# A hybrid encoder block on one core: padded score operands, a fused row maximum, one scaling for eight heads, and another split of the eight token tiles into groups

## The chip, the cores and the metric

The kernel runs on one core of one Trainium2 chip, as one launch, in float32 throughout. The metric is the device time of that launch in microseconds (us). One profiled execution gives the trace; further executions without a profile give the times.

## The reference

One layer over 1024 tokens of width 1024: two attention branches side by side, gated and projected, then a retrieval feed-forward part, then a norm.

```python
n = rmsnorm(h, g_mix); z = n @ w_in          # q, k, v of A and B, gates of A and B
A: 8 query heads, 2 key/value heads of 64, q and k normalised and rotated, softmax over all 1024 keys
B: 8 query heads, 2 key/value heads, keys within 128 positions, relative bias, sink logit in the softmax
h = h + (sigmoid(gA) * (A @ P_A) + sigmoid(gB) * (B @ P_B)) @ W_out
xn = rmsnorm(h, g_ffn)
# per token and each of 8 retrieval heads: two top-16 lists over 128 keys, top 16 of their 256 sums
a = sum_d xn[d] * peer_u[e, d]               # e: one of 16384 experts, 128 chosen per token
h = h + sum_e gate_e * gelu(a_e) * peer_v[e]
y = rmsnorm(h, g_final)
```

## The kernel before

The tokens are eight tiles of 128. They go through the front of the layer in four groups, SIZES = [1, 2, 2, 3] tiles (L30). The front of a group is five stages: queries (L723), attention, gating (L823), project_out with the residual and the norm, and retrieve (the key lists and, per tile, the numbers of the 128 experts of each token). Keys and values of all tiles are made once, before group 0.

The experts are handled in two ways. The tiles of all groups but the last (SLOTTED = 5) are "slotted": slot n of a tile takes the n-th expert of each of its 128 tokens. GpSimd gathers 128 rows of peer_u and, LAG = 20 slots later, 128 rows of peer_v (L1556; 0.5 MB each, rings of five buffers). VectorE makes the dot product (dot, L1475) and later the weighted sum into hcur (add_row, L1490). With 128 slots per tile that is 640 slots. The tiles of the last group (DENSE = 3) are "dense": VectorE and TensorE build a matrix of gate values over all 16384 experts (gate_matrix, L898, 96 batches of four tokens, staged through DRAM), and then 128 blocks of 128 experts are loaded whole (0.5 MB of peer_u and 0.5 MB of peer_v each, load_block). For a block TensorE makes scores_of_block (L907: eight matmuls with 128 x DT operands, DT = 128 * DENSE) and rows_of_block (L916: 2 * DENSE matmuls of 512 columns), ScalarE a Gelu of it (L1127) and VectorE the product with the gates (L1468).

Order: every engine runs its own program. merge (L188) interleaves the steps of a front, or of the dense part, with slots; how many slots go ahead of each step is written down before anything runs, by schedule (L160). It holds, for each kind of step, TensorE's time p, VectorE's time d and the megabytes (front_steps L138, dense_steps L150), stretches all of them by one factor lam, and gives a step of length w = lam * max(p, 1.15 d) the smaller of (w - d) / 2.6 and (0.39 w - mb) / 1.05 slots. lam is searched so that the slots of all stages come to 128 * SLOTTED. Each engine takes its queue strictly in that order.

Attention of a group runs kind 0 (A, global, all 1024 keys), then kind 1 (B, windowed, two or three key tiles), and in each for every tile eight heads; one head of one tile is a step a. In a step: scores (L750) multiplies the 64 rows of a head of qxT with the same 64 rows of kaT or kbT; maxes (L1249) on VectorE makes the row maximum (L1254 for A; for B L1264 scales and adds the bias and L1267 takes the maximum) and its negative; exps (L1006) on ScalarE makes the exponentials and their sums; prob_t (L772) transposes them, prob_copy (L1022) copies them back, values (L786) multiplies with the values. outputs (L1270) on VectorE forms 1/sum (L1276, L1278) and scales the 64 columns of that head into otok (L1282). After eight heads out_t (L800) transposes otok and out_copy (L1033) stores oT. The query operands are written by ScalarE in queries (L987): B at L998, A at L1003, two heads (128 rows) in one copy.

Weights come as 1 MB chunks in a ring of four buffers (load_weights L487), again for every group. gwide holds nT and mixT (L252); mixT serves as the gated sum, later as the retrieval's sub-keys skT (L296); qxT serves as query operand, later as the transposed normed tile.

## Time and profile before

| | us |
|---|---|
| median of 3 runs | 3769.96 |
| lowest and highest | 3729.92, 3793.68 |
| profiled execution, whole | 3775.36 |
| its span | 3773.5 |
| mean granted clock of TensorE over the span | 0.844 of full |

The profiled execution is 0.1% above the median. Its span is the time from the first to the last recorded event, and 2 us lie outside it. All durations come from that one execution. In the rows, PE is TensorE, PEld its weight loads, DVE VectorE, ACT ScalarE, POOL GpSimd, SPq the queue of the engine that issues most DMAs; PEclk is the granted clock as a part of 2.4 GHz.

### The profile page before, as it was taken

The numbers are of one execution on the slowest core, as the hardware profiler recorded it, in microseconds if no ns is written. First come the engines' busy times: TensorE is split into PE (matmuls) and PEld (weight loads), VectorE is DVE, ScalarE is ACT, GpSimd is POOL, SyncE is SP. The second block draws the span as 40 slices with busy tenths as digits, with TensorE's granted clock in tenths as the row PEclk, the third lists the DMA queues.
The fourth block names the chain that finished last, engine by engine and source line by source line (L and its number), as shares of the span: only waits on it lengthen the run. The fifth ranks groups of instructions, "written<-read, shape, count | busy, mean of one in ns | idle before, by whom it ended". The sixth has DMA issues, their size and how long they took to land.

```text
span 3773.5 us, 34874 instructions
## 1 busy us (share of the span) xinstructions
PE 3132.7 (83%) x11282; PEld 2066.4 (55%) x11282; DVE 2576.8 (68%) x5432; ACT 611.5 (16%) x1145; POOL 1420.3 (38%) x1284
## 2 busy tenths in 40 slices
PE   7987898773988665998859156899999999999995
PEld 6776566663667553765445045454545545454552
DVE  3226577689687598778879999676666666666614
ACT  2210232011331002332110045100000000000000
POOL 0000244512446314435661100465555555555502
PEclk9678567887569786667979589999999999999998
DMA  5135557964669937657993234999999999999933
GB/s 182 67 113 195 200 192 287 383 225 158 215 226 375 353 124 260 225 191 257 400 401 134 100 145 190 356 409 391 384 387 378 391 362 369 404 378 382 366 123 117
DMA packets 290191, 1018.68 MB, mean 270 GB/s; under 512 B 28963, under 2 KB 69179, under 8 KB 271836
## 3 DMA queue, kind: packets, MB, share of 16 engines
q0 software_dynamic: 184320, 671.17, 48.1%
q1 hardware_dynamic: 105692, 345.30, 24.3%
q8 instruction: 91, 1.49, 0.2%
q14 instruction: 88, 0.72, 0.1%
HBM read 978.60 MB, written 37.75 MB: 269 GB/s over the span
## 4 chain that ended last, share of the span: by engine, by line
PE 56%; DVE 25%; DMA 11%; issue 5%; ACT 1%; SPq 1%; POOL 1%; DVEq 0%; ACTq 0%; POOLq 0%
PE ps L913 16%; PE ps L921 15%; PE ps L796 5%; DVE hcur L1490 4%; PE ps L762 4%; PE ps L833 3%; DMA wbuf<-in_wpk_dram 3%; DMA vbuf<-in_peer_v_dram,idx 2%; DVE ubuf L1475 2%; PE ps L779 2%; DVE arena L1458 2%; DMA wbuf<-in_peer_v_dram 2%; PE ps L850 2%; PE ps L839 2%; PE ps L769 1%
## 5 line engine op out<-in xcount | busy, mean ns | idle before, releaser
L1556 POOL DMA_INDIRECT ubuf<-in_peer_u_dram,idx x640 | 759.1, 1186 | 1914.7 <-DVE a L1475 1378.5
L1490 DVE SCALAR_TENSOR_TENSOR hcur<-vbuf,w,hcur 128x1024 f32<-128x1024 f32 x640 | 823.6, 1287 | 51.2 <-DMA vbuf<-in_peer_v_dram,idx 49.1
L1556 POOL DMA_INDIRECT vbuf<-in_peer_v_dram,idx x640 | 661.0, 1033 | 411.6 <-DVE hcur L1490 216.3
L1475 DVE CUSTOM_DVE_ANT_0 ubuf<-ubuf,xn 128x1024 f32<-128x1024 f32 x640 | 780.3, 1220 | 39.6 <-DMA ubuf<-in_peer_u_dram,idx 38.2
L913 PE MATMUL ps<-qxT,wbuf 128*128 128x384 f32 x1376 | 461.2, 489 | 13.5 <-DMA wbuf<-in_peer_v_dram 12.1
L913 PEld LDWEIGHTS ps<-qxT,wbuf 128*128 128x128 f32 x1376 | 262.6, 191 | 216.4 <-issue 42.2
L921 PE MATMUL ps<-wbuf,arena 128*128 128x512 f32 x780 | 347.7, 596 | 8.1 <-DVE arena L1468 8.1
L796 PE MATMUL ps<-kv,arena 128*128 128x64 f32 x1376 | 268.3, 371 | 6.0 <-DVE arena L1282 4.5
L796 PEld LDWEIGHTS ps<-kv,arena 128*128 128x128 f32 x1376 | 267.3, 292 | 9.5 <-ACT arena L1031 4.3
L874 PE MATMUL ps<-qxT,wbuf 128*128 128x256 f32 (+2 forms) x1024 | 250.1, 402 | 18.6 <-DMA gwide<-in_skt_dram 17.9
L833 PE MATMUL ps<-gwide,wbuf 128*128 128x256 f32 (+2 forms) x1024 | 251.9, 404 | 2.7 <-ACT oT L1036 2.7
L921 PEld LDWEIGHTS ps<-wbuf,arena 128*128 128x128 f32 x780 | 149.1, 191 | 183.0 <-issue 157.9
L913 PE MATMUL ps<-qxT,kv 128*128 128x384 f32 x672 | 228.4, 494 | 11.7 <-DMA kv<-in_peer_v_dram 11.7
L833 PEld LDWEIGHTS ps<-gwide,wbuf 128*128 128x128 f32 x1024 | 191.1, 208 | 56.3 <-ACT oT L1036 4.3
L874 PEld LDWEIGHTS ps<-qxT,wbuf 128*128 128x128 f32 x1024 | 185.0, 204 | 67.4 <-DMA gwide<-in_skt_dram 19.1
L762 PE MATMUL ps<-kv,qxT 64*128 64x512 f32 x256 | 183.2, 899 | 13.4 <-ACT qxT L1003 13.4
L913 PEld LDWEIGHTS ps<-qxT,kv 128*128 128x128 f32 x672 | 129.8, 194 | 112.8 <-issue 23.3
L1127 ACT ACTIVATE arena<-ps 128x384 f32<-128x384 f32 x86 | 42.1, 490 | 857.9 <-PE ps L913 857.9
L850 PE MATMUL ps<-wbuf,gwide 128*128 128x256 f32 x512 | 123.4, 406 | 66.3 <-DMA wbuf<-in_wpk_dram 36.6
L904 PE MATMUL ps<-arena 128*128 128x128 f32 x768 | 121.1, 311 | 64.6 <-DVE arena L1458 64.6
L839 PE MATMUL ps<-oT,wbuf 128*128 128x256 f32 (+2 forms) x512 | 135.9, 414 | 30.1 <-DMA wbuf<-in_wpk_dram 27.7
L1468 DVE TENSOR_TENSOR arena<-arena 128x384 f32<-128x384 f32 x43 | 24.0, 558 | 198.8 <-ACT arena L1127 198.8
(183 smaller groups left out, 3582.5 us busy)
## 6 DMA issues: line engine op xcount, KB each, us to landing
wbuf<-in_wpk_dram SPq DMA_DIRECT2D x114, 1024.0 KB, 8.1
wbuf<-in_ut_dram SPq DMA_DIRECT2D x86, 512.0 KB, 6.8
wbuf<-in_peer_v_dram SPq DMA_DIRECT2D x86, 512.0 KB, 9.3
kv<-in_ut_dram SPq DMA_DIRECT2D x42, 512.0 KB, 6.8
kv<-in_peer_v_dram SPq DMA_DIRECT2D x42, 512.0 KB, 9.0
g_scratch<-kv SPq DMA_DIRECT2D x16, 1024.0 KB, 4.3
gwide<-g_scratch SPq DMA_DIRECT2D x4, 3072.0 KB, 39.9
arena<-g_scratch SPq DMA_DIRECT2D x4, 3072.0 KB, 38.9
```

Source lines behind the costliest of these rows:

```text
L762: ins = pe.matmul(ps[:, 6 * (a % 2) + b, :], q, kaT[hp, b * 512:(b + 1) * 512], start=True, stop=True)
L796: ins = pe.matmul(ps[:, 4 + tile % 2, (n % NH) * HD:(n % NH + 1) * HD], pt[:, (b - lo) * P:(b - lo + 1) * P], vab[:, b, kind * P + half * ...
L833: ins = pe.matmul(o[:, 0:n * P], w[:, k, cols], nT[:, k, 0:n * P], start=k == 0, stop=k == DK - 1)
L839: ins = pe.matmul(o[:, 0:n * P], w[:, 4 * br + k, cols], oT[:, 4 * br + k, 0:n * P], start=k == 0, stop=k == 3)
L850: ins = pe.matmul(o[:, 0:WC], mixT[:, k, tt * P:(tt + 1) * P], w[:, k, :], start=k == 0, stop=k == DK - 1)
L874: ins = pe.matmul(o[:, 0:n * P], w[:, k, (i % 2) * P:(i % 2 + 1) * P], qxT[:, k, 0:n * P], start=k == 0, stop=k == DK - 1)
L904: ins = pe.matmul(o[:, k * P:(k + 1) * P], e2[:, q % 2, k, :], e1[:, q % 2, k, :], start=True, stop=True)
L913: ins = pe.matmul(ps[:, 4 + b % 2, 0:DT], w[:, k, :], qxT[:, k, 0:DT], start=k == 0, stop=k == DK - 1)
L921: ins = pe.matmul(ps[:, DBANK[tt] + j, :], pw[b % 3][:, tt * P:(tt + 1) * P], v[:, j * 512:(j + 1) * 512], start=b == 0, stop=b == NB - 1)
L1475: dve.tensor_tensor_reduce(ubuf[n % NU][:], ubuf[n % NU][:], xn[:, b, :], 1.0, 0.0, ALU.mult, ALU.add, a16[:, n // TOPK % 2, k:k + 1]).the ...
L1490: dve.scalar_tensor_tensor(out=h, in0=vbuf[n % NV][:], scalar=w16[:, n // TOPK % 2, n % TOPK:n % TOPK + 1], in1=h, op0=ALU.mult, op1=ALU.a ...
L1556: pool.indirect_dma_start(rows[n % ring][:], None, table[:, :], bass.IndirectOffsetOnAxis(indices[:, n:n + 1], 0)).then_inc(landed[n % rin ...
```

## The change

SIZES becomes [1, 2, 3, 2]: the group of three now comes third and its experts go by slots (SLOTTED = 6, 768 slots), and two tiles are dense. Each head's query operand has all 128 rows, its own 64 filled and the other 64 zero; A's lie in qxT, B's in mixT (padA, padB). ScalarE writes the zeros at the start of queries and copies each head apart (two_heads). For B one tensor_tensor_reduce adds the bias (which is now divided by the scale beforehand), scales, and takes the maximum. The sums of eight heads are kept in rowsum and inverted together, and one tensor_tensor scales all eight heads of a tile. The waits on s_on change with it, out_t and out_copy move one step later, and the schedule's table has other numbers.

```diff
--- before.py
+++ after.py
@@ -27,7 +27,7 @@
 D = 1024
 DK = D // P
 NT = S // P
-SIZES = [1, 2, 2, 3]
+SIZES = [1, 2, 3, 2]
 GROUPS = len(SIZES)
 FIRST = [sum(SIZES[:g]) for g in range(GROUPS)]
 GT = max(SIZES)
@@ -139,12 +139,12 @@
 
     n = SIZES[g]
     out = [("q", 3.5, 4.0, 1 / n)] * (2 * n) + [("qb", 1.75 * n, 0.1, 0.5)] * NPAIR + [("qt", 0.11 * n + 0.3, 0.0, 0.0)] * NPAIR
-    out += [("scores a", 2.2, 0.93, 0.1)] * (2 * n * NH) + [("scores b", 1.4, 1.0, 0.1)] * (2 * n * NH) + [("end", 1.0, 0.3, 0.0)] * 4
+    out += [("scores a", 2.0, 0.8, 0.1)] * (2 * n * NH) + [("scores b", 0.8, 0.45, 0.1)] * (2 * n * NH) + [("end", 1.0, 0.3, 0.0)] * 4
     out += [("gate", 1.75 * n, 0.0, 0.5), ("branch", 0.88 * n, 0.3 * n, 0.25)] * (2 * DK) + [("wo", 3.5, 0.42, 1 / n)] * (4 * n)
     out += [("norm", 2.0, 3.0, 1.0)] * (n + 1) + [("sk", 1.0, 0.0, 0.0)]
     out += [("key", 0.9 * n, 0.0, 0.25)] * 2 + ([("key", 0.65 * n, 0.9 * n, 0.17)] * 4 + [("pair", 0.65 * n, 1.35 * n, 0.17)] * 2) * NH
     out += [("expert", 0.0, 4.3, 0.0)] * (4 * n)
-    return [(k, 1.3 * p, d, mb) for k, p, d, mb in out]
+    return [(k, 1.2 * p, d, mb) for k, p, d, mb in out]
 
 
 def dense_steps():
@@ -244,12 +244,14 @@
         sinkb = sb("sinkb", [P, NH])
         st = sb("st", [P, 64])
         rinv = sb("rinv", [P, NT])
+        rowsum = sb("rowsum", [P, 2, 2, NH])
         hst = sb("hst", [P, 3, 8])
         a16 = sb("a16", [P, 2, TOPK])
         ga16 = sb("ga16", [P, 2, TOPK])
         w16 = sb("w16", [P, 2, TOPK])
 
         nT, mixT = gwide[:, 0], gwide[:, 1]
+        padA, padB = qxT[:, :, :], mixT
         kaT = kv[:, 0:S]
         kbT = kv[:, S:2 * S]
         vab = kv[:, 2 * S:4 * S].rearrange("p (t n) -> p t n", t=NT)
@@ -749,8 +751,7 @@
 
             def scores(a, kind, tt, j, half, n, g):
                 T = FIRST[g] + tt
-                hp = slice(64 * half, 64 * half + 64)
-                q = qxT[hp, kind * NPAIR + j, tt * P:(tt + 1) * P]
+                q = (padA, padB)[kind][:, 2 * j + half, tt * P:(tt + 1) * P]
                 if kind == 0:
                     if tt == j == half == 0:
                         for b in range(NBK):
@@ -759,14 +760,14 @@
                     elif a - 2 * NH * FIRST[g] >= 2:
                         pe.wait_ge(s_exp, a - 1)
                     for b in range(2):
-                        ins = pe.matmul(ps[:, 6 * (a % 2) + b, :], q, kaT[hp, b * 512:(b + 1) * 512], start=True, stop=True)
+                        ins = pe.matmul(ps[:, 6 * (a % 2) + b, :], q, kaT[:, b * 512:(b + 1) * 512], start=True, stop=True)
                 else:
                     lo, hi = window(T)
                     if tt == 0 and j == 0:
                         pe.wait_ge(s_exp, a - half)
                     else:
                         pe.wait_ge(s_stt, n - 1)
-                    ins = pe.matmul(ps[:, a % 2, 0:(hi - lo + 1) * P], q, kbT[hp, lo * P:(hi + 1) * P], start=True, stop=True)
+                    ins = pe.matmul(ps[:, a % 2, 0:(hi - lo + 1) * P], q, kbT[:, lo * P:(hi + 1) * P], start=True, stop=True)
                 ins.then_inc(s_S, 1)
 
             def prob_t(a, kind, tt, j, half, n, g):
@@ -787,8 +788,6 @@
                 T = FIRST[g] + tt
                 tile = a // NH
                 pe.wait_ge(s_pta, a + 1)
-                if a:
-                    pe.wait_ge(s_on, a)
                 if n % NH == 0 and tile >= 2:
                     pe.wait_ge(s_oT, tile - 1)
                 lo, hi = (0, NT - 1) if kind == 0 else window(T)
@@ -798,7 +797,7 @@
                 ins.then_inc(s_pv, 1)
 
             def out_t(tile):
-                pe.wait_ge(s_on, NH * (tile + 1))
+                pe.wait_ge(s_on, tile + 1)
                 for q in range(4):
                     ins = pe.transpose(ps[:, 4 + tile % 2, q * P:(q + 1) * P], otok[:, tile % 2, q * P:(q + 1) * P], ident[:])
                 ins.then_inc(s_ot, 1)
@@ -813,8 +812,8 @@
                     yield
                     if 1 <= i <= len(steps):
                         prob_t(*steps[i - 1])
-                    if i > 2 and (i - 2) % NH == 0:
-                        out_t(steps[i - 3][0] // NH)
+                    if i > 3 and (i - 3) % NH == 0:
+                        out_t(steps[i - 4][0] // NH)
                     if i >= 2:
                         values(*steps[i - 2])
                     yield
@@ -984,8 +983,20 @@
                     wait_full(act, ("kt", q))
                     freed(act.copy(kaT[:, T * P:(T + 1) * P], bank(("kt", q))[:, 0:P]), ("kt", q))
 
+            def two_heads(pad, j, w, key):
+
+                wait_full(act, key)
+                act.copy(pad[0:64, 2 * j, 0:w], bank(key)[0:64, 0:w])
+                freed(act.copy(pad[64:128, 2 * j + 1, 0:w], bank(key)[64:128, 0:w]), key)
+
             def queries(g):
                 w = SIZES[g] * P
+                if g:
+                    wait_full(act, ("sc", g - 1, 2 * NH - 1))
+                for pad in (padA, padB):
+                    for half in range(2):
+                        rows = slice(64 - 64 * half, 128 - 64 * half)
+                        act.activation(pad[rows, half::2, 0:w], ident[rows, 0:1].unsqueeze(2).to_broadcast([64, NPAIR, w]), ACT.Copy, scale=0.0)
                 for i, key in enumerate(queries_of(g)):
                     n = NT + 2 * FIRST[g] + i
                     wait_full(act, key)
@@ -994,13 +1005,11 @@
                     yield
                 for j in range(NPAIR):
                     key = ("qb", g, j)
-                    wait_full(act, key)
-                    freed(act.copy(qxT[:, NPAIR + j, 0:w], bank(key)[:, 0:w]), key)
+                    two_heads(padB, j, w, key)
                     yield
                 for j in range(NPAIR):
                     key = ("qt", g, j)
-                    wait_full(act, key)
-                    freed(act.copy(qxT[:, j, 0:w], bank(key)[:, 0:w]), key)
+                    two_heads(padA, j, w, key)
                     yield
 
             def exps(a, kind, tt, j, half, n, g):
@@ -1008,7 +1017,10 @@
                 act.wait_ge(s_mx, a + 1)
                 if a - 2 * NH * FIRST[g] >= 2:
                     act.wait_ge(s_T, a - 1)
-                neg, rs = st[:, 24 + a % 4:25 + a % 4], st[:, 28 + a % 4:29 + a % 4]
+                tile, n8 = a // NH, n % NH
+                if n8 == 0 and tile >= 2:
+                    act.wait_ge(s_on, tile - 1)
+                neg, rs = st[:, 24 + a % 4:25 + a % 4], rowsum[:, tile % 2, 0, n8:n8 + 1]
                 if kind == 0:
                     act.activation(pb[:, a % 2, :], ps[:, 6 * (a % 2):6 * (a % 2) + 2, :].rearrange("p b n -> p (b n)"), ACT.Exp, bias=neg, scale=SCALE,
                                    accum_out=rs).then_inc(s_exp, 1)
@@ -1016,7 +1028,7 @@
                     lo, hi = window(T)
                     w = (hi - lo + 1) * P
                     h = half * 4 + j
-                    act.activation(st[:, 32 + a % 4:33 + a % 4], sinkb[:, h:h + 1], ACT.Exp, bias=neg)
+                    act.activation(rowsum[:, tile % 2, 1, n8:n8 + 1], sinkb[:, h:h + 1], ACT.Exp, bias=neg)
                     act.activation(pb[:, a % 2, 0:w], pb[:, a % 2, 0:w], ACT.Exp, bias=neg, accum_out=rs).then_inc(s_exp, 1)
 
             def prob_copy(a, kind, tt, j, half, n, g):
@@ -1044,8 +1056,8 @@
                     yield
                     if 1 <= i <= len(steps):
                         prob_copy(*steps[i - 1])
-                    if i > 2 and (i - 2) % NH == 0:
-                        out_copy(*steps[i - 3])
+                    if i > 3 and (i - 3) % NH == 0:
+                        out_copy(*steps[i - 4])
                     yield
                 out_copy(*steps[-1])
 
@@ -1173,7 +1185,7 @@
             dve.wait_ge(s_const, 16 * NCONST)
             dve.memset(rbs[32:33, :], NEG).then_inc(s_rbs, 1)
             dve.wait_ge(s_rbs, 1)
-            dve.tensor_copy(rbb, rbs.unsqueeze(2).to_broadcast([33, NH, P])).then_inc(s_rbb, 1)
+            dve.tensor_scalar(rbb, rbs.unsqueeze(2).to_broadcast([33, NH, P]), 1 / SCALE, None, ALU.mult).then_inc(s_rbb, 1)
             wait_full(dve, ("vec",))
             freed(dve.tensor_copy(vcol[:], bank(("vec",))[:, 0:24]), ("vec",))
 
@@ -1261,26 +1273,25 @@
                     if n == NH * FIRST[g]:
                         dve.wait_ge(s_bias, 16 * NH * (g + 1))
                     dve.wait_ge(s_T, a - 1)
-                    dve.scalar_tensor_tensor(out=pb[:, a % 2, 0:w], in0=ps[:, a % 2, 0:w], scalar=SCALE, in1=bias[:, h, b0:b0 + w],
-                                             op0=ALU.mult, op1=ALU.add).then_inc(s_stt, 1)
+                    dve.tensor_tensor_reduce(pb[:, a % 2, 0:w], ps[:, a % 2, 0:w], bias[:, h, b0:b0 + w], SCALE, LOW, ALU.add, ALU.max,
+                                             mx).then_inc(s_stt, 1)
                     dve.wait_ge(s_stt, n + 1)
-                    link(dve.tensor_reduce(mx, pb[:, a % 2, 0:w], AX, ALU.max))
                     dve.tensor_scalar(neg, mx, sinkb[:, h:h + 1], -1.0, ALU.max, ALU.mult).then_inc(s_mx, 1)
 
             def outputs(a, kind, tt, j, half, n, g):
-                h = half * 4 + j
+
                 tile = a // NH
-                rs, es = st[:, 28 + a % 4:29 + a % 4], st[:, 32 + a % 4:33 + a % 4]
-                dve.wait_ge(s_exp, a + 1)
+                r, es = rowsum[:, tile % 2, 0, :], rowsum[:, tile % 2, 1, :]
+                dve.wait_ge(s_pv, a + 1)
                 if kind:
-                    link(dve.tensor_tensor(rs, rs, es, ALU.add))
-                ri = st[:, 52 + a % 4:53 + a % 4]
-                link(dve.reciprocal(ri, rs))
-                dve.wait_ge(s_pv, a + 1)
+                    link(dve.tensor_tensor(r, r, es, ALU.add))
+                link(dve.reciprocal(r, r))
                 if tile >= 2:
                     dve.wait_ge(s_ot, tile - 1)
-                dve.tensor_scalar(otok[:, tile % 2, h * HD:(h + 1) * HD], ps[:, 4 + tile % 2, (n % NH) * HD:(n % NH + 1) * HD],
-                                  ri, None, ALU.mult).then_inc(s_on, 1)
+                dve.tensor_tensor(otok[:, tile % 2, :].rearrange("p (half j e) -> p j half e", half=2, j=NPAIR),
+                                  ps[:, 4 + tile % 2, :].rearrange("p (j half e) -> p j half e", half=2, j=NPAIR),
+                                  r.rearrange("p (j half) -> p j half", half=2).unsqueeze(3).to_broadcast([P, NPAIR, 2, HD]),
+                                  ALU.mult).then_inc(s_on, 1)
 
             def attention(g):
                 steps = list(attention_steps(g))
@@ -1288,7 +1299,7 @@
                     if i < len(steps):
                         maxes(*steps[i])
                     yield
-                    if i >= 2:
+                    if i >= 2 and (i - 1) % NH == 0:
                         outputs(*steps[i - 2])
                     yield
 
```

## Rows read from the trace of the kernel before

**Rows 1.** The page: span, busy time of each engine, shares of the chain by engine.
```profile
span 3773.5 us, 34874 instructions
PE 3132.7 (83%) x11282; PEld 2066.4 (55%) x11282; DVE 2576.8 (68%) x5432; ACT 611.5 (16%) x1145; POOL 1420.3 (38%) x1284
...
PE 56%; DVE 25%; DMA 11%; issue 5%; ACT 1%; SPq 1%; POOL 1%; DVEq 0%; ACTq 0%; POOLq 0%
```

**Rows 2.** Windows over the span: length, busy times (instructions), granted clock, DMA share, GB/s.
```profile
0.00:388.00 388.00, 316.14 (x1711) 269.19 (x1712) 142.06 (x465) 77.03 (x192) 0.41 (x5) 0.82 0.38 135
388.00:914.00 526.00, 414.59 (x1631) 324.47 (x1630) 384.31 (x942) 101.90 (x200) 180.44 (x171) 0.73 0.67 240
914.00:944.00 30.00, 11.82 (x43) 7.81 (x41) 26.19 (x54) 7.50 (x21) 12.89 (x12) 0.67 0.97 350
944.00:1058.00 114.00, 106.86 (x419) 75.32 (x418) 83.55 (x136) 37.18 (x51) 53.83 (x50) 0.63 0.70 231
1058.00:1132.00 74.00, 67.32 (x241) 47.69 (x241) 59.04 (x139) 27.86 (x73) 28.59 (x28) 0.58 0.60 205
1132.00:1234.00 102.00, 90.98 (x382) 77.73 (x381) 78.08 (x114) 15.19 (x25) 63.11 (x56) 0.90 0.96 378
1234.00:1303.00 69.00, 39.02 (x164) 32.90 (x163) 35.49 (x53) 7.02 (x13) 26.44 (x24) 0.75 0.98 388
1303.00:1434.00 131.00, 80.81 (x381) 69.70 (x380) 127.42 (x474) 9.82 (x22) 17.49 (x16) 0.84 0.37 122
1434.00:1482.00 48.00, 25.66 (x84) 14.61 (x82) 44.44 (x88) 10.48 (x28) 20.19 (x17) 0.82 0.85 292
1482.00:1645.00 163.00, 155.32 (x642) 111.44 (x643) 123.06 (x204) 57.90 (x80) 80.97 (x76) 0.68 0.73 250
1645.00:1753.00 108.00, 97.77 (x312) 67.30 (x311) 84.58 (x203) 36.76 (x106) 41.43 (x38) 0.52 0.58 187
1753.00:1906.00 153.00, 125.57 (x380) 73.96 (x379) 124.31 (x169) 22.26 (x30) 106.75 (x92) 0.91 0.97 378
1906.00:1989.00 83.00, 56.71 (x239) 45.52 (x238) 59.14 (x85) 9.70 (x19) 44.96 (x41) 0.81 0.98 386
1989.00:2186.00 197.00, 90.95 (x325) 56.80 (x323) 190.26 (x702) 10.29 (x20) 26.14 (x24) 0.73 0.32 106
2186.00:2400.00 214.00, 142.12 (x823) 118.27 (x824) 188.96 (x522) 103.09 (x101) 27.20 (x25) 0.88 0.54 201
2400.00:3720.00 1320.00, 1296.16 (x3496) 667.46 (x3495) 789.64 (x1057) 70.82 (x154) 670.52 (x601) 0.99 0.92 355
3720.00:3773.00 53.00, 14.85 (x35) 6.27 (x33) 36.29 (x37) 6.72 (x14) 18.93 (x15) 0.67 0.53 188
```

**Rows 3.** The same view, two global steps at the lower and two at the full clock.
```profile
964.10:981.90 17.80, 17.80 (x58) 12.48 (x57) 10.48 (x17) 4.43 (x6) 6.53 (x7) 0.50 0.57 178
1556.90:1567.40 10.50, 10.14 (x60) 7.17 (x60) 10.39 (x18) 4.22 (x6) 6.57 (x6) 1.00 0.85 294
```

**Rows 4.** Timeline of VectorE in that second window: start us, us, engine, line, operation.
```profile
1556.98 1.21 DVE L1475 CUSTOM_DVE_ANT_0 ubuf<-ubuf,xn 128x1024 f32<-128x1024 f32 x1
...
1559.32 0.16 DVE L1278 RECIPROCAL st<-st 128x1 f32<-128x1 f32 x1
1559.51 0.28 DVE L1282 TENSOR_SCALAR arena<-ps,st 128x64 f32<-128x64 f32 x1
1559.71 1.22 DVE L1254 TENSOR_REDUCE st<-ps 128x1 f32<-128x1024 f32 x1
```

**Rows 5.** Groups by line and shape: busy us, mean ns of one | idle us before, releaser.
```profile
L1027 ACT COPY arena<-ps 128x1024 f32<-128x1024 f32 x64 | 64.6, 1009 | 99.9 <-PE ps L796 99.8
...
L1267 DVE TENSOR_REDUCE st<-arena 128x1 f32<-128x384 f32 x48 | 26.6, 553 | 1.7
L1264 DVE SCALAR_TENSOR_TENSOR arena<-ps,arena 128x384 f32<-128x384 f32 x48 | 26.5, 553 | 17.2 <-PE ps L769 17.0
...
L1203 DVE TENSOR_TENSOR gwide<-ps,vcol 128x512 f32<-128x512 f32 x16 | 10.4, 684 | 13.3 <-PE ps L693 13.2
```

## The prediction, made before the changed kernel had run

> **What bounds the kernel now.** I read the page first. TensorE is busy for 83% of the span, VectorE for 68%, and TensorE holds 56% of the chain that ended last, VectorE 25%, DMA 11% [rows 1]. An average over so different stages says little, so I cut the span into stages [rows 2]: group 0 (0 to 388), group 1 (388 to 914), then the parts of group 2, with two tiles (queries; A; B; gating; projection and norm; keys and experts, from 914 to 1434), the same six parts of group 3, with three tiles (to 2186), the gate matrix (to 2400), the 128 dense blocks (to 3720) and the tail. GpSimd issues two gathers per slot, so half of its count in a row is the number of slots of that stretch.
>
> The reader is to see four limits there. Queries, keys and experts are VectorE's: 127 of 131 us busy, 190 of 197. Gating, projection and norm are DMA's: share 0.96 to 0.98, at 378 to 388 GB/s. The blocks are TensorE's: 1296 of 1320 us busy, clock 0.99, 10.31 us per block, with DMA already at 0.92. And attention is TensorE's at the wrong clock: busy 107 of 114 us in A, but the granted clock is 0.63 in A and 0.52 to 0.58 in B. Two A steps at 1.2 GHz take 17.8 us with VectorE idle for 7 of them; two at 2.4 GHz take 10.5 us with VectorE busy for 10.4 [rows 3]. So at the full clock a step is VectorE's.
>
> **Price of a slot.** At the full clock VectorE goes from the start of the dot product to the next operation in 1559.32 - 1556.98 = 2.34 us [rows 4]; that is a slot where VectorE binds. It moves 1.05 MB, so where DMA binds it costs 1.05 / 0.384 = 2.73 us, with 384 GB/s as the middle of the saturated rows [rows 2].
>
> **The change, part by part.** The number of slots per stage follows from the schedule's own arithmetic with the new table. Before it is 91, 91, 143 and 315; after 128, 204, 130 and 306 (768). The dense part has 18 of its slots in the gate matrix and 288 in the blocks. A two-tile group gets 10 in the queries, 29 in A, 11 in B with its end, 38 in gating, 15 in projection and norm, 25 in keys and experts; the three-tile group 18, 43, 17, 61, 23 and 42.
>
> *Padding.* It adds no TensorE column. What it can change is the clock. In gating TensorE is busy for 91 of 102 us and has clock 0.90; in A it is busy for more, 107 of 114, and has 0.63 [rows 2]. So being busy does not decide alone. Attention differs by its 64-row scores, its transposes and its 64-column products; only the first changes. Scores are the largest stream of a step, 1024 columns, and I take it that with all rows filled the full clock holds for nearly all of A and most of B. A is then VectorE's: two steps with three slots take 10.5 us, so the rest of one step is (10.5 - 3 x 2.34) / 2 = 1.74 us; the inversion and scaling in it (1559.71 - 1559.32 = 0.39) go, which leaves 1.35.
> A, two tiles: 16 x 1.35 + 29 x 2.34 = 90 us (114 now). Three tiles: 24 x 1.35 + 43 x 2.34 = 133 (163 now). TensorE's 4.45 us per step (half of 8.9 [rows 3]) lie under 5.6.
>
> *B.* Now two passes of 0.55 us each [rows 5] plus the negation and three small operations. The fused one does not appear in the trace; it lies between one pass (0.55) and two (1.11); I take 0.63, one pass and the 0.08 that the dot product pays to read its accumulator, and keep 0.47 x 64 steps = 30 us as the other end. A step is then some 0.85 us, with 4 us at the ends of the stage: 16 x 0.85 + 11 x 2.34 + 4 = 43 us (74 now), three tiles 24 x 0.85 + 17 x 2.34 + 4 = 64 (108 now).
> The one scaling per tile has 512 columns from PSUM, nearest row 0.68 us [rows 5]; with the sum and inversion 1 us x 16 tiles, 0.1 us a step, and inside the rounding. VectorE now waits for a tile's last values product, once in eight steps instead of in each; queued behind it are slots, of which at most one step's worth is late. ScalarE's new wait for the scaling two tiles back is over long before.
>
> *Zeros and split copies.* Per group four operations over 64 rows and 4w elements, two tiles: 1024 elements, 1.0 us each by the copy of that width [rows 5], so 4 us, three tiles 6 us, and the copies of each head pair double. This stands on ScalarE ahead of the copies that VectorE's rotation waits for, and in a stage that VectorE sets, so I count it in full: 4 and 8 us. It would be 0 if slots covered it.
>
> *Queries.* 30 us with 6 slots now; 30 + 4 x 2.34 + 4 = 44. Three tiles: 48 with 8.5 slots; 48 + 9.5 x 2.34 + 8 = 78.
>
> *Gating.* Bytes now 102 x 0.378 = 38.6 MB, of which 28 slots are 29.4; the weights are 9.2. After: (9.2 + 38 x 1.05) / 0.384 = 128 us (102 now). Three tiles: 57.8 - 46 x 1.05 = 9.5; (9.5 + 61 x 1.05) / 0.384 = 191 (153 now).
>
> *Projection and norm.* 69 + 3 x 2.73 = 77; three tiles 83 + 2.5 x 2.73 = 90.
>
> *Keys and experts.* 131 - 8 x 2.34 = 112 without slots; 112 + 25.5 x 2.34 = 172. Three tiles 197 - 12 x 2.34 = 169; 169 + 42 x 2.34 = 267 (197 now).
>
> A two-tile front comes to 44 + 90 + 43 + 128 + 77 + 172 = 554 us (520 and 526 now), the three-tile one to 78 + 133 + 64 + 191 + 90 + 267 = 823 (752 now). Both are longer, for 137 more slots.
>
> *Group 0.* No slots. Eight A steps from 8.9 towards 4.45 would give 36 us; part of the stretch has the full clock already (0.82 over the window), so A and B together give 34, less 4 for zeros: 388 to 358.
>
> *Gate matrix.* 214 - 12.5 x 2.34 = 185 for 96 batches; 64 batches 123, plus 5 for the wait at its end that does not shrink, plus 18 x 2.34 = 42: 170.
>
> *Blocks.* TensorE's work falls by a third, 10.31 to 6.87 us. DMA does not follow: now 1320 x 0.355 = 468.6 MB; less 12.5 slots (13 MB) and a third of the gate reads (6 MB) is 450 MB, and 450 / 0.384 = 1171 us, 9.15 per block. VectorE needs 2.25 x 2.34 + 0.5 = 5.8 of that. So DMA is late next and of the 440 us taken off TensorE only 149 come out.
>
> *Tail.* 53 to 50, one final norm less.
>
> Sum: 358 + 554 + 823 + 554 + 170 + 1171 + 50 = 3680, with the 2 us outside the span 3682, against 3775 for the profiled execution (-2.5%) and 3770 for the median, which is practically the same.
>
> **What the Trainium skill says against it.** The row is the one above: busy in A as in gating, clock 0.63 against 0.90 [rows 2]. The Trainium skill, "TensorE: Matmul & The Clock Gate", Part 1, has the clock follow how busy the engine has been, and its section on LDWEIGHTS says of the row count that it "doesn't matter here". By that rule filling rows changes nothing. The trace does not bear the first half out as the whole story, but cannot exclude that transposes and narrow products hold the clock down. That is rival 1. The skill's "DMA: Bandwidth & Descriptors" gives ~358 GB/s as the HBM limit of a core; over gating and projection the rows have 378 to 388, and the measurement decides. By the page's figure the blocks would be an estimated 450 / 0.358 = 1257 us, 86 more.
>
> **Rivals.**
> 1. *The clock stays (slower).* A keeps its mixture, 114 + 2 (the few fast steps hold more slots) = 116, and B is TensorE's at 1.2 GHz: three eighths of 8.9 is 3.3 us a step, 16 x 3.3 + 5 = 58. Together 174 instead of 133, twice 41; three tiles 166 + 84 = 250 instead of 197, 53; group 0 loses 20 of its gain. 3682 + 82 + 53 + 20 = 3837. For it: transposes and 64-column products stay. Against it: the full clock did hold for stretches of A with half-filled scores, so they are near what is wanted. It decides once the granted clock of A stays under about 0.75. Chance 0.15.
> 2. *The cover is thinner (within 2%).* VectorE would be near full in queries, keys, experts and A, and DMA in gating and blocks, each feeding the other through five buffers and one strict order. If every stage comes out 2 to 3% above its limit, the sum is 3755 to 3790; I take 3765. For it: rows 2 show 0.92 of DMA in the blocks, not 1. Against it: gating held 0.96 to 0.98 already. Chance 0.20.
> 3. *TensorE's clock falls in the blocks (slower).* With 6.87 us of work in 9.15, TensorE idles in each block. In projection, busy 0.57, the clock was 0.75 [rows 2]. At 0.75 the work takes 9.2 us and the two limits meet; at 0.65 it takes 10.6, 128 x 1.4 = 185 us more, 3867. Against it: busy 0.89 had 0.90, and waiting blocks let TensorE work without gaps again. Chance 0.05.
> 4. *More DMA.* If the blocks reach 400 GB/s and zeros are hidden, 3682 - 47 - 20 = 3615. Chance 0.05.
>
> **How the numbers follow.** My case has 0.55, with an own range of 3635 to 3740. A measurement can tell about 2% from no change, that is 3770 x 0.98 = 3695. Of my case 0.36 lies under it and 0.19 within 2%; with rival 4 and a little of rival 2, faster gets 0.44. Same: 0.19 and most of rival 2 (0.17), 0.36. Slower: rivals 1 and 3, 0.20. The range of 3610 to 3840 takes in rival 4 and rival 1 at its price; outside are rival 3 and mishaps on both sides.
>
> **What would show it.** Right: clock above 0.9 in A with steps near 5.6 us; B near 2.7 us a step; gating at DMA share 0.96 or more and near 128 and 191 us; keys and experts near 172 and 267; a block every 9.15 us with DMA share near 1 and TensorE waiting for DMA; group 0 near 358. Wrong: A still at 0.6 to 0.7 (the padding step), blocks at 7 to 8 us (DMA's limit misjudged) or over 10 (the clock or the order of the queues), or fronts that gain nothing from attention.

## The result, and the profile after

The changed kernel takes 3580.9 us (median of 4 runs, 3580.6 to 3588.2) beside 3754.5 us for the kernel before in the same comparison; the ratio is 0.956 with a 95% interval of 0.950 to 0.963. (The ratios leave out runs over 1.5% above the fastest of the same kernel, here the one of 3793.7 us, so a ratio is not exactly the quotient of two medians.) The forecast was 3682 us, 2.5% faster. It went the forecast way, but 101 us further, and the time lies outside the range of 3610 to 3840. The profiled execution has a span of 3579.0 us.

From the page (span, busy times, chain by engine; answers to [rows 1]):

```profile
span 3579.0 us, 33687 instructions
...
PE 2511.7 (70%) x10511; PEld 1819.7 (51%) x10511; DVE 2762.2 (77%) x5383; ACT 608.4 (17%) x1181; POOL 1764.2 (49%) x1540
...
DMA 20%; issue 7%; POOL 3%; DVE 2%; ACT 0%; POOLq 0%; DVEq 0%; ACTq 0%
```

TensorE lost 620 us of busy time. The chain could be followed back only to the start of the blocks, at 2442 us, so its shares add up to 32% of the span and say nothing of the fronts. In the blocks DMA leads it, where before 85% of the chain from 2400 us on were the two groups of matmuls of the blocks (L913, L921). The windows of the changed kernel, cut at the same stages as [rows 2] (groups 0 and 1 whole; then queries, A, B, gating, projection and norm, keys and experts, first of the three-tile group 2 and then of the two-tile group 3; then gate matrix, blocks, tail). The busy times are in the order PE, PEld, DVE, ACT, POOL:

```profile
0.00:350.00 350.00, 272.92 (x1709) 236.99 (x1709) 133.26 (x428) 85.03 (x207) 2.93 (x7) 0.92 0.43 152
350.00:887.00 537.00, 354.68 (x1624) 285.47 (x1624) 453.87 (x985) 112.27 (x217) 273.03 (x244) 0.82 0.83 310
887.00:955.00 68.00, 29.75 (x81) 17.00 (x82) 61.43 (x110) 18.52 (x40) 37.85 (x32) 0.68 0.85 298
955.00:1095.00 140.00, 108.40 (x660) 79.39 (x659) 136.29 (x188) 60.67 (x84) 92.75 (x90) 0.96 0.94 343
1095.00:1172.00 77.00, 59.32 (x322) 40.53 (x322) 67.67 (x144) 39.57 (x109) 46.73 (x42) 0.93 0.81 274
1172.00:1353.00 181.00, 133.00 (x381) 76.81 (x380) 153.06 (x203) 19.49 (x26) 133.60 (x117) 0.86 1.00 396
1353.00:1453.00 100.00, 59.06 (x238) 46.91 (x237) 74.08 (x107) 13.52 (x25) 56.19 (x53) 0.76 1.01 404
1453.00:1711.00 258.00, 118.08 (x412) 78.99 (x410) 253.21 (x783) 15.08 (x27) 89.98 (x78) 0.74 0.57 192
1711.00:1750.00 39.00, 17.78 (x48) 11.81 (x48) 36.09 (x68) 12.34 (x31) 19.25 (x17) 0.66 0.95 357
1750.00:1841.00 91.00, 74.02 (x431) 54.30 (x431) 90.14 (x124) 39.18 (x54) 65.84 (x62) 0.92 0.96 354
1841.00:1894.00 53.00, 39.24 (x205) 29.76 (x204) 43.67 (x95) 24.06 (x71) 27.82 (x26) 0.84 0.72 244
1894.00:2015.00 121.00, 87.02 (x377) 73.56 (x376) 97.78 (x138) 19.45 (x30) 83.34 (x74) 0.89 1.02 410
2015.00:2084.00 69.00, 38.60 (x167) 32.68 (x166) 45.96 (x65) 7.16 (x14) 33.22 (x33) 0.75 1.01 408
2084.00:2258.00 174.00, 64.11 (x290) 54.29 (x289) 169.48 (x527) 8.40 (x19) 58.77 (x51) 0.69 0.59 200
2258.00:2428.00 170.00, 113.69 (x540) 103.74 (x541) 153.45 (x382) 68.70 (x68) 45.26 (x42) 0.68 0.64 225
2428.00:3521.00 1093.00, 941.78 (x3046) 597.47 (x3044) 751.06 (x1001) 59.39 (x154) 671.17 (x562) 0.94 1.03 405
3521.00:3579.00 58.00, 0.25 (x1) 0.00 (x0) 41.74 (x44) 5.55 (x11) 26.46 (x21) 0.54 0.65 233
```

The reader is to see three things. With two tiles the granted clock rose from 0.63 to 0.92 in A and from 0.58 to 0.84 in B, with three tiles from 0.68 to 0.96 and from 0.52 to 0.93, though TensorE is busy for a smaller part of both than before. A is now VectorE's (busy for 90.1 of 91 us). And where the forecast had put DMA's limit at 384 GB/s, these windows show 396 to 410: in gating, in projection, and for 1093 us on end in the blocks.

One A step at the full clock on VectorE, from the timeline of the changed kernel (start us, us, engine, line, operation). L1266 is the row maximum, L1486 the dot product of a slot. From one row maximum to the next are 6.06 us with two slots: 2 x 2.34 for the slots and 1.38 for all the rest, 1.35 in the forecast.

```profile
999.49 1.21 DVE L1266 TENSOR_REDUCE st<-ps 128x1 f32<-128x1024 f32 x1
...
1000.80 1.25 DVE L1486 CUSTOM_DVE_ANT_0 ubuf<-ubuf,xn 128x1024 f32<-128x1024 f32 x1
...
1003.18 1.21 DVE L1486 CUSTOM_DVE_ANT_0 ubuf<-ubuf,xn 128x1024 f32<-128x1024 f32 x1
...
1005.55 1.21 DVE L1266 TENSOR_REDUCE st<-ps 128x1 f32<-128x1024 f32 x1
```

The new operations, from the groups by line and shape (busy us, mean ns of one | idle before): the fused maximum takes as long as one of the two passes of [rows 5], and its accumulator read 82 ns more; the scaling of eight heads 0.69 us.

```profile
L1276 DVE CUSTOM_DVE_ANT_0 arena<-ps,arena 128x384 f32<-128x384 f32 x48 | 26.5, 552 | 12.5 <-PE ps L770 12.4
...
L1291 DVE TENSOR_TENSOR arena<-ps,rowsum 128x512 f32<-128x512 f32 x16 | 11.1, 691 | 0.6
...
L1276 DVE DVE_READ_ACCUMULATOR2_ANT st<- 128x1 f32 x64 | 5.3, 82 | 0.0
```

### The profile page after: what moved, and what is told of

Same layout as the page of the kernel before. It is cut to its first block and busy times, and to the rows that moved or that the text cites. A ratio compares the mean times of both kernels' runs of the same rounds, so it can differ in the third digit from the quotient of the medians.

```text
span 3579.0 us, 33687 instructions
## 1 busy us (share of the span) xinstructions
PE 2511.7 (70%) x10511; PEld 1819.7 (51%) x10511; DVE 2762.2 (77%) x5383; ACT 608.4 (17%) x1181; POOL 1764.2 (49%) x1540
## 5 line engine op out<-in xcount | busy, mean ns | idle before, releaser
L1567 POOL DMA_INDIRECT ubuf<-in_peer_u_dram,idx x768 | 911.2, 1187 | 1370.2 <-DVE a L1486 828.7
L1501 DVE SCALAR_TENSOR_TENSOR hcur<-vbuf,w,hcur 128x1024 f32<-128x1024 f32 x768 | 986.9, 1285 | 234.2 <-DMA vbuf<-in_peer_v_dram,idx 229.7
L1486 DVE CUSTOM_DVE_ANT_0 ubuf<-ubuf,xn 128x1024 f32<-128x1024 f32 x768 | 938.7, 1223 | 181.6 <-DMA ubuf<-in_peer_u_dram,idx 175.5
L1567 POOL DMA_INDIRECT vbuf<-in_peer_v_dram,idx x768 | 852.8, 1110 | 421.8 <-issue 221.8
L912 PE MATMUL ps<-qxT,wbuf 128*128 128x256 f32 x1376 | 321.4, 388 | 25.8 <-DMA wbuf<-in_peer_v_dram 24.5
L920 PE MATMUL ps<-wbuf,arena 128*128 128x512 f32 x520 | 252.7, 631 | 59.9 <-DVE arena L1479 59.9
L795 PEld LDWEIGHTS ps<-kv,arena 128*128 128x128 f32 x1376 | 171.1, 199 | 2.9 <-ACT arena L1043 2.9
L912 PE MATMUL ps<-qxT,kv 128*128 128x256 f32 x672 | 157.1, 388 | 20.5 <-DMA kv<-in_peer_v_dram 20.5
L849 PEld LDWEIGHTS ps<-wbuf,gwide 128*128 128x128 f32 x512 | 106.4, 210 | 127.3 <-DVE gwide L1321 71.7
L763 PE MATMUL ps<-kv,qxT 128*128 128x512 f32 x256 | 135.0, 656 | 36.8 <-ACT qxT L990 36.8
```

The costliest lines, as they stand in the source:

```text
L763: ins = pe.matmul(ps[:, 6 * (a % 2) + b, :], q, kaT[:, b * 512:(b + 1) * 512], start=True, stop=True)
L795: ins = pe.matmul(ps[:, 4 + tile % 2, (n % NH) * HD:(n % NH + 1) * HD], pt[:, (b - lo) * P:(b - lo + 1) * P], vab[:, b, kind * P + half * ...
L849: ins = pe.matmul(o[:, 0:WC], mixT[:, k, tt * P:(tt + 1) * P], w[:, k, :], start=k == 0, stop=k == DK - 1)
L912: ins = pe.matmul(ps[:, 4 + b % 2, 0:DT], w[:, k, :], qxT[:, k, 0:DT], start=k == 0, stop=k == DK - 1)
L920: ins = pe.matmul(ps[:, DBANK[tt] + j, :], pw[b % 3][:, tt * P:(tt + 1) * P], v[:, j * 512:(j + 1) * 512], start=b == 0, stop=b == NB - 1)
L1486: dve.tensor_tensor_reduce(ubuf[n % NU][:], ubuf[n % NU][:], xn[:, b, :], 1.0, 0.0, ALU.mult, ALU.add, a16[:, n // TOPK % 2, k:k + 1]).the ...
```

## The experiments

All ratios are against the kernel before in the same comparison, with 95% intervals. Kernels with full-row scores in A repeat within about 0.3%; the kernel before, e2 and e4, with 64 rows in A, only within 1 to 3%.

| kernel | us | ratio (interval) |
|---|---|---|
| the change | 3580.9 | 0.956 (0.950 to 0.963) |
| e1 padding alone | 3628.8 | 0.971 (0.963 to 0.979) |
| e2 split alone | 3759.1 | 1.005 (1.001 to 1.009) |
| e3 all but the split | 3579.1 | 0.958 (0.950 to 0.966) |
| e4 all but the padding | 3749.8 | 1.001 (0.996 to 1.007) |
| e5 two passes in B | 3613.5 | 0.964 (0.957 to 0.971) |
| e6 scaling per head | 3628.2 | 0.968 (0.961 to 0.975) |
| e7 16 rows of odd peer_v blocks | 3544.3 | 0.945 (0.938 to 0.952) |
| e8 old schedule table | 3578.5 | 0.955 (0.948 to 0.962) |
| e9 padding in A only | 3637.6 | 0.970 (0.965 to 0.974) |
| e10 odd peer_v blocks not loaded | 3504.0 | 0.934 (0.930 to 0.938) |
| c1 39 slots moved to the blocks | 3531.8 | 0.941 (0.936 to 0.945) |
| c2 64 slots moved to the blocks | 3515.0 | 0.936 (0.932 to 0.940) |

**e1, padding alone.** The kernel before with padA and padB, the zeros and two_heads, and nothing else.

```diff
-                hp = slice(64 * half, 64 * half + 64)
-                q = qxT[hp, kind * NPAIR + j, tt * P:(tt + 1) * P]
+                q = (padA, padB)[kind][:, 2 * j + half, tt * P:(tt + 1) * P]
...
-                        ins = pe.matmul(ps[:, 6 * (a % 2) + b, :], q, kaT[hp, b * 512:(b + 1) * 512], start=True, stop=True)
+                        ins = pe.matmul(ps[:, 6 * (a % 2) + b, :], q, kaT[:, b * 512:(b + 1) * 512], start=True, stop=True)
...
```

> The kernel before with the padded query operands alone (split [1,2,2,3], separate maximum and per-head scaling kept, same slots). Theory (filled rows hold the full clock, attention then runs at VectorE's 5.2 us per A step): A of groups 1 to 3 falls from 114, 114 and 163 us to about 84, 84 and 126, group 0 by about 30, B by about 25 in all, zeros and split copies cost about 20: ratio near 0.96 (3600 us), granted clock in A above 0.9. Rival (the clock follows how long TensorE is busy, rows do not matter): clock in A stays at 0.63, the time is that of before plus 0 to 20 us, ratio 1.00 to 1.005.

Measured 3629 us, 0.971. Its A windows (groups 1 to 3):

```profile
381.00:457.00 76.00, 68.32 (x418) 50.86 (x416) 66.73 (x122) 36.84 (x51) 43.83 (x40) 0.97 0.80 273
866.00:952.00 86.00, 71.55 (x422) 53.20 (x421) 83.18 (x138) 36.44 (x52) 52.10 (x50) 0.95 0.88 303
1377.00:1504.00 127.00, 108.81 (x639) 81.08 (x640) 121.84 (x202) 56.63 (x79) 79.25 (x76) 0.93 0.89 314
```

A is at clock 0.93 to 0.97 and at 76, 86 and 127 us, as the theory had it, and the rival is refuted. The time is 29 us above the 3600 expected, but the parts came out: the expectation's own terms (30, 30 and 37 us in A, 30 in group 0, 25 in B, less 20) make 132, and the two profiled executions lie 145 us apart (3773.5 and 3628.5). The profiled execution of the kernel before is itself 29 us above the median of this comparison, 3746.7. B fell only from 74 and 108 us to 70 and 98, with VectorE busy for 58 and 84 of them.

**e2, split alone.** SIZES = [1, 2, 3, 2] in the kernel before.

```diff
-SIZES = [1, 2, 2, 3]
+SIZES = [1, 2, 3, 2]
```

> The kernel before with the split [1,2,3,2] alone, its old schedule table. Theory: the dense part shrinks by about 270 us (blocks limited by DMA at 405 GB/s, near 1090 to 1130 us), the fronts grow by 137 slots, in part hidden in A at the lower clock: about 3700, ratio 0.98 to 1.00. Rival (the whole gain comes from taking a dense tile off TensorE): ratio near 0.956, as the whole change.

Measured 3759 us, 1.005: no gain. The rival is refuted, and the 3700 expected was too low as well. Gate matrix and blocks:

```profile
2490.00:2650.00 160.00, 103.45 (x533) 93.92 (x534) 148.96 (x376) 68.59 (x67) 38.43 (x35) 0.75 0.60 212
2650.00:3690.00 1040.00, 915.46 (x3048) 589.91 (x3047) 693.91 (x930) 58.96 (x153) 639.90 (x519) 0.95 1.03 404
```

They take 1200 us instead of 1534, 334 less, but the fronts end at 2490 us instead of 2186, 304 later. With its old table this kernel has 486 slots in the fronts of groups 1 to 3, where the kernel before has 325.

**e3, all but the split.** The changed kernel with SIZES = [1, 2, 2, 3] and the table of before (e8 shows that the table carries nothing).

> The whole change but the split: [1,2,2,3] with the old schedule table. Theory: fronts as before less about 200 us of attention, gate matrix and blocks as before (214 and 1320): about 3570, within 1.5% of the changed kernel, so that the split is worth nothing by itself. Rival (the split carries the gain): about 3700 to 3750.

Measured 3579.1 us, as the change (3580.9). Both halves came out: the fronts end at 1987 us instead of 2186, and the rest takes 1591 us, as before (1588).

**e4, all but the padding.** The changed kernel with 64-row scores, no zeros, one copy per pair.

```diff
-                q = (padA, padB)[kind][:, 2 * j + half, tt * P:(tt + 1) * P]
+                hp = slice(64 * half, 64 * half + 64)
+                q = qxT[hp, kind * NPAIR + j, tt * P:(tt + 1) * P]
...
```

> The changed kernel with 64-row score operands again (no zeros, one copy for two heads). Theory: A falls back to the mixture of clocks (granted clock 0.6 to 0.7, two-tile A about 115 us instead of 83 to 91, three tiles 165 instead of 140, group 0 27 us longer), B near 60 and 85 us; 20 us of zeros and copies come off: about 3680. Rival (rows do not matter to the clock): 3560 to 3580, a little faster than the changed kernel.

Measured 3749.8 us: 169 us above the changed kernel, 70 more than expected, and no better than the kernel before. Its windows of A and B in group 2:

```profile
1040.00:1194.00 154.00, 137.24 (x637) 98.52 (x638) 137.56 (x189) 61.46 (x84) 95.31 (x92) 0.75 0.87 317
1194.00:1304.00 110.00, 106.52 (x343) 73.91 (x342) 69.64 (x145) 42.82 (x109) 44.18 (x41) 0.53 0.59 191
```

B is what I had taken too low: at clock 0.53 TensorE is busy for 107 of 110 us, 4.4 us for each of the 24 steps. The fused maximum and the one scaling buy next to nothing without the clock: e2, which has neither, took 3759.1 us, and e4 3749.8.

**e9, padding in A only.** B's query operands stay at 64 rows, so the two stages can be read apart.

```diff
-                q = (padA, padB)[kind][:, 2 * j + half, tt * P:(tt + 1) * P]
+                hp = slice(64 * half, 64 * half + 64)
+                q = padA[:, 2 * j + half, tt * P:(tt + 1) * P] if kind == 0 else padB[hp, j, tt * P:(tt + 1) * P]
...
```

> The changed kernel with A's query operands padded and B's left at 64 rows. Theory (filled rows hold the clock): granted clock in A as in the changed kernel, 0.92 to 0.96; in B it falls to 0.5 to 0.6 as without padding (B then near 70, 105 and 65 us instead of 59, 77 and 53): about 50 us more, less 10 for zeros and copies, 3620. Rival (once A has raised the clock, B keeps it): 3570 to 3585.

Measured 3637.6 us, 57 above the changed kernel. Group 2, A and then B:

```profile
966.00:1108.00 142.00, 111.46 (x660) 81.57 (x658) 136.35 (x188) 60.88 (x84) 92.99 (x90) 0.95 0.94 340
1108.00:1208.00 100.00, 94.12 (x324) 63.74 (x324) 69.16 (x144) 41.78 (x109) 44.68 (x41) 0.59 0.65 211
```

In one execution, the stage with filled rows has clock 0.95, and the next one, where TensorE is busy for more of the time (94 of 100 us against 111 of 142), has 0.59; with padding the same stage had 0.93. The clock falls with the rows, stage by stage.

**e5, two passes in B,** and **e6, scaling per head:** each of VectorE's two savings undone by itself, by the lines of before. e6 also puts back TensorE's wait for every single scaling. The edit of e5:

```diff
-                    dve.tensor_tensor_reduce(pb[:, a % 2, 0:w], ps[:, a % 2, 0:w], bias[:, h, b0:b0 + w], SCALE, LOW, ALU.add, ALU.max,
-                                             mx).then_inc(s_stt, 1)
+                    dve.scalar_tensor_tensor(out=pb[:, a % 2, 0:w], in0=ps[:, a % 2, 0:w], scalar=SCALE, in1=bias[:, h, b0:b0 + w],
+                                             op0=ALU.mult, op1=ALU.add).then_inc(s_stt, 1)
...
+                    link(dve.tensor_reduce(mx, pb[:, a % 2, 0:w], AX, ALU.max))
...
```

> The changed kernel with the bias added in one pass and the maximum taken in another, as before. Theory (B is VectorE's): one more pass of about 0.5 us in each of 64 B steps, less the accumulator read of 0.08: about 25 us more, 3605. Rival (the pass was hidden behind DMA or TensorE): under 8 us.

> The changed kernel with the sum inverted and the output scaled for every head apart. Theory: 0.39 us more in each of 64 A steps and 0.5 in each of 64 B steps, less 16 x 1 us: about 40 us more, 3620. Rival (hidden): under 10 us.

Measured +32.6 and +47.3 us. Neither is hidden. VectorE's busy time over the span grows by 33 us in e5 (2795.2 instead of 2762.2) and by 38 in e6 (2800.5); whether the 9 us on top in e6 are TensorE's wait was not tried.

**e7 and e10, fewer bytes in the blocks.** In e7 only 16 of 128 rows of peer_v are loaded for 61 of the blocks (28 MB fewer), in e10 nothing of them (32 MB fewer). Both multiply by what the buffer holds. The edit of e10:

```diff
-                sp.dma_start(block_v(b), v_blocks[b]).then_inc(s_blk[b % NRING], 16)
+                if b % 2 == 0 or b < NRING:
+                    sp.dma_start(block_v(b), v_blocks[b]).then_inc(s_blk[b % NRING], 16)
...
```

> The changed kernel, but of every second dense block (61 of the 128) only 16 of the 128 rows of peer_v are loaded; the products run on what the buffer holds. 28 MB fewer. Theory (the blocks are limited by DMA at 405 GB/s): 28 / 0.405 = 69 us less, 3510. Rival (limited by the order in which VectorE and TensorE wait for each other, DMA merely busy): under 20 us less.

> The changed kernel, but for every second dense block from the sixth on peer_v is not loaded at all (61 loads, 32 MB fewer); the products run on what the buffer holds. Theory (the blocks are limited by the DMA engines' time): 60 to 80 us less, 3505 to 3520. Rival (limited by the gathers' way from issue to landing and their five buffers, as the load of 16 rows suggests with its 37 us): about 35 us less, 3545.

e7 gave 37 us, which fitted neither theory; e10 gave 77, so the loads' bytes do set the time: 32 / 0.077 = 416 GB/s. A stretch of e7's blocks and one of e10's:

```profile
2650.00:2870.00 220.00, 190.98 (x628) 122.74 (x627) 152.35 (x204) 10.60 (x30) 145.53 (x121) 0.95 1.03 396
```

```profile
2428.00:2920.00 492.00, 446.54 (x1473) 287.85 (x1472) 355.44 (x476) 29.39 (x76) 328.12 (x268) 0.94 1.03 405
```

Both have DMA at share 1.03, but e7 moves 396 GB/s in it and e10 405. The pages show where e7's other half went (queue, packets, MB, share of 16 engines' span), the changed kernel first and then e7:

```profile
q0 software_dynamic: 221184, 805.40, 59.9%
q1 hardware_dynamic: 96636, 329.57, 23.9%
```

```profile
q0 software_dynamic: 221184, 805.40, 61.3%
q1 hardware_dynamic: 89804, 301.58, 22.3%
```

q1 holds the block loads: its time fell from 855 to 790 us, 65 less, near the 69 expected. q0 holds the gathers, the same packets and bytes in both, and its time rose from 2144 to 2173 us. So the gathers beside the small loads took longer; why was not tried.

**e8, old table.** The changed kernel with the two lines of the table and the factor 1.3 of before.

> The changed kernel with the schedule's table of before (longer attention steps, TensorE's times stretched by 1.3), so that more slots fall into attention. Theory: every stretch is full on VectorE or DMA, so moving slots between them changes little: within 1% of the changed kernel. Rival: the table carries part of the gain, over 40 us more.

Measured 3578.5, no difference, though the slots stand elsewhere (128, 221, 137 and 282 in groups 1 to 3 and the dense part, where the changed kernel has 128, 204, 130 and 306).

**c1 and c2, slots moved into the blocks.** Both are e3 (the split [1, 2, 2, 3] with the rest of the change) with another spread of the slots. Before, the slots ended long before the blocks did; two windows of the kernel before, finer than [rows 2], show it:

```profile
2400.00:3450.00 1050.00, 1030.34 (x2778) 530.14 (x2776) 694.32 (x927) 57.79 (x125) 596.18 (x536) 0.99 1.00 386
3450.00:3720.00 270.00, 265.83 (x720) 137.32 (x719) 95.32 (x133) 13.03 (x29) 74.34 (x66) 0.99 0.62 233
```

The schedule's search never goes under lam = 1, where the blocks would take more slots than the fronts leave them, so it runs out of slots first. c1 and c2 give the dense steps their full share and take the slots from the front of group 3.

```diff
-    lo, hi = 1.0, 8.0
+
+    def slots(i, lam, p, d, mb):
+        if i < len(stages) - 2:
+            return slots_at(1.0, p, d, mb)
+        if i < len(stages) - 1:
+            return slots_at(lam, p, d, mb)
+        w = max(p, 1.15 * d)
+        return max(min((w - d) / 2.6, (0.39 * w - mb) / 1.05), 0.0)
+
+    lo, hi = 0.1, 8.0
...
```

> The split [1,2,2,3] with all other parts of the change, and a schedule that fills the blocks up to their last one: 39 slots move from the front of group 3 (104 instead of 143) into the blocks (354 instead of 315). Theory: in the last 270 us of the blocks DMA has been at share 0.62 while TensorE sets the pace, so the slots cost nothing there and save 2.4 us each in the front: 3579 - 90 = about 3490. Rival (the blocks pay for them with DMA waits): 3550 to 3580.

> As c1 with 64 slots moved (79 and 379), 2.85 per block. Theory: the front saves about 150 us, the blocks need 540 MB in 1320 us, 409 GB/s, just over what DMA gave, and pay 15 to 30: 3445 to 3465. Rival (the limit of DMA with TensorE's reads is nearer to 390): blocks 60 us longer, about 3490.

(0.41 in place of 0.39 in c2.) Measured 3531.8 and 3515.0 us, c2 being 1.8% under the change. Both are faster than e3, but neither as fast as its theory had it (3490, and 3445 to 3465), and c2 lies above its rival's 3490 too. In c1 the front of group 3 did save what was expected, 606 us instead of e3's 691. From there to the last block it took 1577 us instead of 1552, and the tail 53 instead of 39: with slots up to the last block, TensorE's matmuls wait 49 us for block loads instead of 25, and the last sums run after TensorE has ended. c2 saved only 21 us more in that front for 25 slots, where VectorE no longer sets the pace in A: from 1332 to 1436 us it is busy for 83 us and TensorE for 100. Its first stretch of blocks, three dense tiles wide:

```profile
2100.00:2430.00 330.00, 318.98 (x859) 164.11 (x858) 244.34 (x318) 19.75 (x41) 220.48 (x190) 0.98 1.03 407
2430.00:2770.00 340.00, 317.90 (x851) 163.30 (x851) 223.75 (x296) 19.13 (x41) 200.43 (x172) 0.97 0.99 384
```

## Why the prediction was wrong in size, step by step

**The step that failed: DMA's rate.** The forecast priced every stretch that DMA binds at 384 GB/s, "the middle of the saturated rows". Those rows were not at the limit. Gating stood at share 0.96 to 0.97, and the block row of [rows 2], 355 at 0.92, was a mean over 1050 us at share 1.00 with 386 GB/s and 270 us at 0.62 with 233, where the slots had run out. The page of the kernel before already had higher rates, in slices of 94 us:

```profile
GB/s 182 67 113 195 200 192 287 383 225 158 215 226 375 353 124 260 225 191 257 400 401 134 100 145 190 356 409 391 384 387 378 391 362 369 404 378 382 366 123 117
```

400 and 401 are the stretch from 1792 to 1981 us, in the gating and projection of group 3, which [rows 2] gives as 378 and 386 over wider windows; 409 and 404 are in the blocks. In the changed kernel's blocks, at share 1.03, DMA moves 405 GB/s, and 407 in the first ones of c2, with three dense tiles. A block took 8.54 us, not 9.15. The blocks moved 1093 us x 405 = 443 MB, forecast 450: of the 78 us less than 1171, the rate makes about 60 and the bytes 18. With 405 in place of 384 in all its DMA terms, the forecast's own sum would be about 3598 us. By stage, forecast minus measured is 8 (group 0), 17 (group 1), -1 (group 2), 7 (group 3), 0 (gate matrix), 78 (blocks), -8 (tail), together 101. Within the fronts larger terms cancel: gating of the three groups took 118, 181 and 121 us where the forecast had 128, 191 and 128 (27 less, by the rate and, in the first two, by about two slots each that stand in other stages), the queries 30 less, B 39 more. The range's fast end allowed 400 GB/s, and that for the blocks alone; it was too narrow for rates that the page already showed.

**Padding.** The step and its size came out: A at 90 and 133 us forecast, 83, 91 and 140 measured; "above 0.9" for the clock, 0.92 to 0.96 measured. Rival 1 was priced at 155 us above the forecast; the kernel that makes it happen, e4, is 169 above the changed one. Its 3.3 us for a B step at the lower clock, worked out from the columns, was too low: in [rows 2] TensorE is busy for 67.32 us over 16 B steps and for 97.77 over 24, 4.2 and 4.1 each. The Trainium skill, "TensorE: Matmul & The Clock Gate", Part 1, lets the clock follow how busy TensorE is. e9 disagrees: busy 0.79 with clock 0.95 in A, busy 0.94 with clock 0.59 in B. The Trainium skill's words on the row count that the prediction quotes, from Part 2 of the same page, are about the time of a weight load, so they were no evidence on the clock. Zeros in the rows are enough here; no run has data in them to compare with. Nor does a run tell whether it is the number of rows that counts or that 64-row scores take the two halves of the rows in turn.

**B and its VectorE work.** The fused pass at 0.63 us was right (0.55 + 0.08). The stage took 59, 77 and 53 us, not 43, 64 and 43. Its windows hold 13, 20 and 13 slots and not 11, 17 and 11, since slots stand somewhat later in the queues than the schedule's steps; that is 7 x 2.34 = 16 us of the 39. The rest is VectorE's waiting, which I put down to the ends of the stage, where two steps are still on their way through transposes and values: over the three B windows it is idle for 33 us, where I had 4 us a stage, 12 in all.

**Zeros and split copies.** Counted at 4 and 8 us, measured near nothing: the queries take 29, 68 and 39 us with them and 33, 66 and 38 without (e4). The queries are 30 us under the 44, 78 and 44 forecast (the working of the 44 gives 43.4); 16 of that are the zeros, the rest I have not traced.

**Keys and experts, gate matrix.** 173, 258 and 174 against 172, 267 and 172; 170 against 170. Adding 2.34 us per slot to a stage that VectorE sets is exact enough.

**The blocks.** That DMA takes over from TensorE and gives back most of the 440 us was right, and the size of the limit is the miss above. Rival 3 did not come: the clock stayed at 0.94 with TensorE busy for 0.86.

**Where the gain comes from.** The forecast added the parts up and did not see how they hang together. Padding alone gives 2.9%. Without it the other parts together give nothing (e4): TensorE, at 1.2 GHz for most of attention, covers what VectorE saves. With it, VectorE's two savings give 50 us together at the old split (e1 to e3). At the new split, undone one at a time, they are worth 33 and 47; no run undoes both there, so it is open whether their 80 add up. With both in place the split is worth nothing (e3), and without padding or savings neither (e2).

## What to carry to other kernels

A TensorE that is busy without a gap and still has half its clock can be held there by operands that fill half of the rows; here zeros in the other half cost no columns and took the clock of attention from 0.52 to 0.68 up to 0.84 to 0.96. Before a mean rate is used as a limit, cut its stretch finely enough to see where the demand ended, and look for the highest rate that any slice of the page holds. When slots or chunks are spread by a plan, look at the last tenth of every stage: an engine that idles there is where to move work to.

## What was not expected of the hardware

DMA's busy share of 1.00 is not yet the ceiling: it goes with 386 GB/s in the blocks before and 396 in the changed kernel's gating, while the blocks after have 1.03 with 405. Nor does the share give the rate, as e7 has 1.03 with 396. Loads of 16 rows instead of 128 gave back far less time than their bytes (e7 37 us for 28 MB, e10 77 us for 32 MB), and it was the gathers beside them that took longer. And the granted clock of attention follows the rows that are filled, even with zeros: in B with three tiles it is 0.52 to 0.59 with 64 rows (before, e4, e9) and 0.93 with 128.
